# The first layer's experts in plain float32, tokens in groups of 32, experts sorted by load

### What does this kernel compute?

```python
def moe(h, w_router, b_router, w_e_gate, w_e_up, w_e_down):
    aff = jax.nn.sigmoid(jnp.matmul(h, w_router, preferred_element_type=jnp.float32))
    sel = aff + b_router.astype(jnp.float32)
    group_score = lax.top_k(sel.reshape(-1, N_GROUPS, EXPERTS_PER_GROUP), TOP_K)[0].sum(-1)
    g_idx = jnp.argmax(group_score, axis=-1)
    in_group = (jnp.arange(N_EXPERTS) // EXPERTS_PER_GROUP)[None, :] == g_idx[:, None]
    _, top_idx = lax.top_k(jnp.where(in_group, sel, -jnp.inf), TOP_K)
    w_top = jnp.take_along_axis(aff, top_idx, axis=-1)
    w_top = w_top / jnp.sum(w_top, axis=-1, keepdims=True)
    gates = jnp.einsum('nk,nke->ne', w_top,
                       jax.nn.one_hot(top_idx, N_EXPERTS, dtype=jnp.float32)).astype(h.dtype)
    y = jnp.zeros_like(h)
    for e in range(N_EXPERTS):
        he = jax.nn.silu(h @ w_e_gate[e]) * (h @ w_e_up[e])
        y = y + gates[:, e:e + 1] * (he @ w_e_down[e])
    return y
```

### What was edited?

The first layer's experts take raw chunks as plain float32; their splits and three products are gone, while the mixers keep theirs. An expert's tokens are taken in groups of 32, and each group is multiplied in four column tiles of PE, one for each quarter of the output columns; gate and up chunks of the same rows are streamed together. The experts are sorted by load on DVE (0 and 1 stay first), and get 4, 4, 4, then eight times 3, then five times 2 groups; SP reads the order from a register to address the weights. The ring has 24 raw chunks, 16 of them in the buffers of raw and split chunks, 8 in the former buffer of h. Results are scattered in quarter rows of 1 KB, one indirect DMA a group. The last expert's result stays on chip.

```diff
 CAP = (128, 64)
+GROUP = 32
+FIXED = 2
+GROUPS = (4, 4, 4) + 8 * (3,) + 5 * (2,)
+RING0 = 24
...
+def stream0():
+
+    order = []
+    for e in range(NE + 1):
+        if e < NE:
+            order += [(kind, e, m) for m in range(4) for kind in ("g", "u")]
+        if e:
+            order += [("d", e - 1, ch) for ch in range(4)]
+    return order
 
...
+    def q_slot(n):
+        k = n % RING0
+        if k < 8:
+            return ring16[:, (k + 4) % 8, :, :]
+        if k < 16:
+            return ring16[:, 8 + (k - 8) // 2 + 4 * (k % 2), :, :]
+        return ring_h[:, k - 16, :, :]
+
...
+            if i == 0:
+                for n, (kind, e, m) in enumerate(q_stream):
+                    if n < 4:
+                        if n == 0:
+                            sp.wait_ge(ada_used, 2 * AG * 4)
+                    elif n < 8:
+                        sp.wait_ge(lo_ready, nb - 8 + n + 1)
+                    elif n < 16:
+                        sp.wait_ge(w_used, nb - 4 + (n - 8) // 2 + 1)
+                    elif n == 16:
+                        wait_tile(sp, (i, "h2", 3, 1))
+                    elif n == 20:
+                        sp.wait_ge(h_out, 16 * len(tiles[i]))
+                        sp.wait_ge(rt_ord, 1)
+                    elif n >= RING0:
+                        sp.wait_ge(r_used, q_free[n - RING0])
+                    if (kind, m) == ("g", 0) and e >= FIXED:
+                        at_e = sp.value_load(order[0:1, e:e + 1], min_val=0, max_val=NE - 1)
+                        chosen_e = bass.ds(at_e, 1)
+                    elif e < FIXED:
+                        chosen_e = slice(e, e + 1)
+                    if kind == "d":
+                        sel_e = chosen_of[e]
+                        src = w_e_down[0, sel_e, m * P:(m + 1) * P, :].rearrange("a p (h n) -> p (a h) n", h=2)
                     else:
...
 
                 def fetch(e):
+                    rows = GROUP * GROUPS[e]
                     if e >= 2:
...
+                        pool.wait_ge(bank7_free, 1 + e // 4)
+                        pool.wait_ge(u_t, e - 1)
+                    pool.indirect_dma_start(xg[0:rows, e % 2, :], None, hbuf,
+                                            bass.IndirectOffsetOnAxis(ap=ids[0:rows, e:e + 1], axis=0),
                                             bounds_check=T - 1, oob_is_err=False).then_inc(e_in[e % 2], 16)
 
                 def store(e):
...
+                    pool.wait_ge(u_y, e + 1)
+                    pool.wait_ge(u_yb, wide_before(e + 1))
+                    for g in range(GROUPS[e]):
+                        pool.indirect_dma_start(yquarter, bass.IndirectOffsetOnAxis(ap=row4[:, e, g:g + 1], axis=0),
+                                                ytile[:, e % 2, g * (D // 4):(g + 1) * (D // 4)], None,
+                                                bounds_check=4 * ROWS - 1, oob_is_err=False).then_inc(e_out[i][e % 2], 16)
 
                 pool.wait_ge(h_out, 16 * len(tiles[i]))
                 wait_emptied(pool, (i, "ids", 0))
...
                 wait_emptied(pool, (i, "ids", 1))
                 for e in range(1, 4):
                     fetch(e)
...
                 pool.wait_ge(rt_loc, i + 1)
                 pool.wait_ge(pad_out, 16 * PADS)
...
+            def turn_tokens(e):
+                rows = GROUP * GROUPS[e]
+                pe.wait_ge(e_in[e % 2], 16 * (e // 2 + 1))
+                if e:
+                    pe.wait_ge(u_xa, e)
+                    pe.wait_ge(u_xb, e)
                 for k in range(KT):
                     d0 = (k // CK) * CK * P + k % CK
...
+                    m = pe.transpose(ps[:, 4 + k // 4, (k % 4) * rows:(k % 4 + 1) * rows],
+                                     xg[0:rows, e % 2, d0:d0 + CK * P - 1:CK], ident[0:rows, 0:rows])
+                m.then_inc(u_t, 1)
+
+            def into_hidden(e):
+                pe.wait_ge(u_xa, e + 1)
+                pe.wait_ge(u_xb, e + 1)
+                if e:
+                    pe.wait_ge(u_he, e)
+                for m_ in range(4):
+                    n = q_place[("g", e, m_)]
+                    for n_ in (n, n + 1):
+                        pe.wait_ge(q_in[n_ % RING0], q_value(n_))
+                    for k in range(CK):
+                        kt = CK * m_ + k
+                        for g in range(GROUPS[e]):
+                            for q in range(4):
+                                m = pe.matmul(ps[GROUP * q:GROUP * (q + 1), g // 2, (g % 2) * 2 * P:(g % 2 + 1) * 2 * P],
+                                              xT0[:, kt, GROUP * g:GROUP * (g + 1)], q_pair(n)[:, :, k, q * P:(q + 1) * P],
+                                              start=kt == 0 and g % 2 == 0, stop=kt == KT - 1, skip_group_check=True)
+                    m.then_inc(r_used, 1)
+
+            def turn_hidden(e):
+                pe.wait_ge(u_he, e + 1)
+                if e:
+                    pe.wait_ge(u_hc, e)
+                for g in range(GROUPS[e]):
+                    m = pe.transpose(ps[:, 6, g * P:(g + 1) * P], he0[:, g, :], ident)
+                m.then_inc(u_ht, 1)
+
+            def down(e):
+                pe.wait_ge(u_hc, e + 1)
+                if e:
+                    pe.wait_ge(u_y, e)
+                    pe.wait_ge(u_yb, wide_before(e))
                 for ch in range(4):
...
+                    n = q_place[("d", e, ch)]
+                    pe.wait_ge(q_in[n % RING0], q_value(n))
+                    if e == NE - 1:
+                        for q in range(2):
+                            m = pe.matmul(ps[HC * q:HC * (q + 1), 2, :], heT0[:, ch // 2, HC * (ch % 2):HC * (ch % 2 + 1)],
+                                          q_slot(n)[:, q, :], start=ch == 0, stop=ch == 3, skip_group_check=True)
+                    else:
+                        for g in range(GROUPS[e]):
+                            for q in range(4):
+                                m = pe.matmul(ps[GROUP * q:GROUP * (q + 1), 2 + g // 2, (g % 2) * 2 * P:(g % 2 + 1) * 2 * P],
+                                              heT0[:, g, GROUP * ch:GROUP * (ch + 1)],
+                                              q_slot(n)[:, q // 2, (q % 2) * 2 * P:(q % 2 + 1) * 2 * P],
+                                              start=ch == 0 and g % 2 == 0, stop=ch == 3, skip_group_check=True)
+                    m.then_inc(r_used, 1)
 
...
+                turn_tokens(0)
+                for e in range(NE):
+                    into_hidden(e)
+                    if e < len(LATER):
+                        later_ids(e)
+                    if e < NE - 1:
+                        turn_tokens(e + 1)
                     if e:
...
+                        down(e - 1)
+                    if e == NE - 2:
+                        pe.wait_ge(picked, 7)
+                        pe.wait_ge(bank7_free, 4)
+                        for t in range(4):
+                            m = pe.transpose(ps[:, 7, t * P:(t + 1) * P],
+                                             marked[:, t, :, :].rearrange("p q s -> p (q s)"), ident)
+                        m.then_inc(bank7_full, 1)
+                    turn_hidden(e)
+                down(NE - 1)
+                pe.wait_ge(bank7_free, 5)
+                pe.wait_ge(u_y, NE)
...
+            def gated0(e):
+                act.wait_ge(r_used, q_done("u", e))
+                if e:
+                    act.wait_ge(u_he, e)
+                act.activation(sg0[:, 0:GROUPS[e], :], by_group("g", GROUPS[e]), ACT.Silu).then_inc(u_sg, 1)
+
+            def result0(e):
+                act.wait_ge(r_used, q_done("d", e))
+                if e == NE - 1:
+                    act.activation(ylast[:, :], ps[:, 2, :], ACT.Copy).then_inc(u_y, 1)
+                    return
+                if e >= 2:
+                    act.wait_ge(e_out[i][e % 2], 16 * done_groups(e - 2))
+                act.activation(ytile[:, e % 2, 0:CW], ps[:, 2, :], ACT.Copy).then_inc(u_y, 1)
...
+        def sort_experts(step):
+
+            count = rank[:, 4, :]
+            if step == 1:
+                link(stt(sort_key[:, :], count, float(NE), cs(C_KE, NE), ALU.mult, ALU.add))
+                link(dve.tensor_scalar(sort_key[:, 0:FIXED], cs(C_KE, FIXED), 1.0e5, None, ALU.mult))
+                link(dve.tensor_tensor(perm[:, :, :], spread(sort_key[:, :].unsqueeze(1), [P, NE, NE]),
+                                       spread(sort_key[:, :].unsqueeze(2), [P, NE, NE]), ALU.is_gt))
+                link(dve.tensor_reduce(place_of_e[:, :], perm[:, :, :], AX.X, ALU.add))
+            elif step == 2:
+                link(dve.tensor_tensor(perm[:, :, :], spread(place_of_e[:, :].unsqueeze(1), [P, NE, NE]),
+                                       spread(cs(C_IOTA, NE).unsqueeze(2), [P, NE, NE]), ALU.is_equal))
+                link(dve.tensor_tensor(permuted[:, 0, :, :], perm[:, :, :], spread(cs(C_KE, NE).unsqueeze(1), [P, NE, NE]), ALU.mult))
```

(209 more changed lines are left out.)

311 lines of the change are left out of this document (102 added, 209 removed).

### Where does the old version spend its time?

One profiled execution on the slowest core, in us unless ns is written; L12 is line 12 of the kernel. 1 busy time (PEld: TensorE's weight loads), 2 busy tenths in 40 slices (PEclk: granted clock), 3 DMA queues, 4 the chain that ended last, 5 costly groups with the idle time before them and its releaser, 6 DMA issues.

```text
span 1497.4 us, 21622 instructions
## 1 busy us (share of the span) xinstructions
PE 1388.3 (93%) x8144; PEld 1054.0 (70%) x8144; DVE 797.8 (53%) x1319; ACT 668.0 (45%) x1105; POOL 170.0 (11%) x195
## 2 busy tenths in 40 slices
PE   4899999999998995899999996999998897999996
PEld 2777778885556874788888875998895696655652
DVE  2412354325774627899999976477338665111113
ACT  3632122234664316588888865563337643000001
POOL 5301110002320000041111111000000000000001
PEclk8899999999998996899999998999999998999997
DMA  9974564335872233699999985364331168999996
GB/s 372 339 274 141 194 237 158 86 98 196 255 225 85 87 110 139 205 399 382 402 381 371 370 320 181 99 189 147 99 125 59 68 226 318 415 415 415 415 415 253
DMA packets 117064, 361.92 MB, mean 242 GB/s; under 512 B 13938, under 2 KB 14259, under 8 KB 116338
## 3 DMA queue, kind: packets, MB, share of 16 engines
q1 hardware_dynamic: 91232, 272.81, 49.5%
q0 software_dynamic: 24992, 85.77, 15.9%
q10 hardware_dynamic: 754, 2.15, 0.4%
HBM read 341.38 MB, written 29.36 MB: 248 GB/s over the span
## 4 chain that ended last, share of the span: by engine, by line
PE 83%; DMA 7%; DVE 4%; ACT 4%; issue 1%; ACTq 0%; POOL 0%; SPq 0%; DVEq 0%; POOLq 0%
PE ps L602 19%; PE ps L604 18%; PE ps L603 18%; PE ps L1253 7%; PE ps L1275 3%; PE ps L880 3%; DMA w_raw<-in_w_ada 3%; PE ps L1056 2%; PE ps L1236 2%; PE ps L1033 2%; DMA ring<-in_w_e_down 1%; DMA ring_h<-in_w_e_down 1%; PE ps L1193 1%; PE ps L1044 1%; DMA w_raw<-in_w_in 1%
## 5 line engine op out<-in xcount | busy, mean ns | idle before, releaser
L598 DVE TENSOR_TENSOR w_lo<-w_raw,w_hi 128x1024 fp32r<-128x1024 f32 x224 | 270.4, 1222 | 318.9 <-ACT w_hi L594 317.4
L594 ACT ACTIVATE w_hi<-w_raw 128x1024 fp32r<-128x1024 f32 x224 | 235.7, 1058 | 332.4 <-PE ps L604 314.6
L602 PE MATMUL ps<-h_hi,w_hi 128*128 128x512 f32 (+1 forms) x704 | 249.4, 354 | 12.5 <-DVE h_lo L1772 6.9
L603 PE MATMUL ps<-h_lo,w_hi 128*128 128x512 f32 (+1 forms) x704 | 247.4, 351 | 0.0
L604 PE MATMUL ps<-h_hi,w_lo 128*128 128x512 f32 (+1 forms) x704 | 247.3, 351 | 0.0
L602 PEld LDWEIGHTS ps<-h_hi,w_hi 128*128 128x128 f32 x704 | 134.2, 191 | 35.0 <-DVE h_lo L1772 7.3
L604 PEld LDWEIGHTS ps<-h_hi,w_lo 128*128 128x128 f32 x704 | 134.1, 190 | 18.9
L603 PEld LDWEIGHTS ps<-h_lo,w_hi 128*128 128x128 f32 x704 | 134.2, 191 | 18.6
L598 DVE TENSOR_TENSOR w_lo_more<-w_raw,w_hi_more 128x1024 fp32r<-128x1024 f32 x96 | 114.3, 1220 | 3.6
L594 ACT ACTIVATE w_hi_more<-w_raw 128x1024 fp32r<-128x1024 f32 x96 | 100.9, 1060 | 21.9 <-PE ps L604 18.4
L565 POOL DMA_DIRECT2D w_raw<-in_w_ada x84 | 60.3, 727 | 337.5 <-PE ps L880 332.6
(11 more groups left out here) (325 smaller groups left out, 2552.2 us busy)
## 6 DMA issues: line engine op xcount, KB each, us to landing
w_raw<-in_w_ada POOLq DMA_DIRECT2D x84, 512.0 KB, 5.4
w_raw<-in_w_e_gate SPq DMA_DIRECT2D x64, 512.0 KB, 5.4
w_raw<-in_w_e_up SPq DMA_DIRECT2D x64, 512.0 KB, 7.5
w_raw<-in_w_e_down SPq DMA_DIRECT2D x64, 512.0 KB, 6.6
w_raw<-in_w_in SPq DMA_DIRECT2D x56, 512.0 KB, 3.8
ring<-in_w_e_up SPq DMA_DIRECT2D x40, 512.0 KB, 15.0
w_raw<-in_w_gate SPq DMA_DIRECT2D x32, 512.0 KB, 4.8
ring<-in_w_e_down SPq DMA_DIRECT2D x32, 512.0 KB, 15.3
```

The source lines that it names most:

```text
L594: act.activation(whi(n), raw[:, slot(n), :, :], ACT.Copy).then_inc(hi_ready, 1)
L598: dve.tensor_tensor(wlo(n), raw[:, slot(n), :, :], whi(n).bitcast(F32), ALU.subtract).then_inc(lo_ready, 1)
L602: pe.matmul(acc, sh, mh, start=first, stop=False, skip_group_check=True)
L603: pe.matmul(acc, sh, ml, start=False, stop=False, skip_group_check=True)
```

### How long did it take before?

| what | us |
|---|---|
| time, median of 3 runs (1496.97 to 1503.3) | 1500.64 |
| span of the profiled execution | 1497.4 |
| PE busy | 1388.3 |
| DVE busy | 797.8 |
| ACT busy | 668.0 |

### What was predicted before the run?

Transfers were to bound the first layer's experts: 235 us from near 602 to 837, plus a 5 us tail and 8 us of imperfect overlap, gives 850 against 901.4. Saving about 50 us gave 1452 us, range 1438 to 1484.

### Faster or slower?

The edit cost 0.7% of the run time.

The changed kernel takes 1509.65 us (median, 1505.35 to 1514.29) against 1500.64 us: 1.007 of the kernel before, with a 95% interval of 1.0047 to 1.0092. It is slower by about 9 us, or 0.7%, where about 50 us less were forecast. Its profiled execution has a span of 1507.8 us, against 1497.4.

A forecast was written before the change was run, and what follows sets the result against it.

The forecast's parts named there:

- That DVE and ACT leave the path: First layer's experts: removing every split of an expert weight and the three products takes DVE and ACT off the path.
- the price of a narrow matmul, 60 to 80 ns: First layer's experts on PE: 2,184 narrow matmuls at 60 to 80 ns each, 130 to 175 us of matmuls.
- The better overlap: Narrow matmuls on PE: four column tiles might overlap better than two, giving 60 to 80 ns instead of 112 ns.
- a sum at 112 ns, 279 us: PE's work in the first layer's experts would be 279 us if each narrow matmul took 112 ns.
- The transfers become the bound: First layer's expert stage: 88 MB of weights and about 8 MB of token rows at 411 GB/s take 235 us.
- PE starts near 602: Start of the first layer's expert stage: near 602 us, with the end of the transfers near 837.
- the sort adds 1 or 2 us: Sorting the experts by load adds 1 or 2 us, inside the time already counted.
- The end of the stage: Behind the first layer's expert transfers: a tail of 5 us and some 8 us of imperfect overlap, ending at 850.

### Why was the prediction wrong?

**The main cause.** Plain float32 in narrow matmuls saved PE almost nothing, and PE set the length of the expert stage (from the first expert product to the combination of the results). So the stage gained 19.4 us and not 50. The stretches around it then cost 29.8 us: 7.5 us at its start, 14.2 us at its end and 8.1 us in the rest of the kernel. At the start the preloaded weights ran ahead of the token rows that the first expert waits for. With one wait that holds the first down weights back until the first gather has landed, the kernel took 1498.09 us, 0.9997 of the kernel before, instead of 1509.65 us, 1.007. Even there the stage was 23.3 us shorter than before and the span only 1.8 us, as the end still took 14.1 us more and the rest of the kernel 8.8 us more.

**That DVE and ACT leave the path: right.** Their busy times fell from 797.8 and 668.0 us to 566.2 and 455.8 us. Inside the stage PE waits for them 1.9 us in all.

**The step that failed: the price of a narrow matmul, 60 to 80 ns.** The prediction took a row of the second layer, 48 matmul records in 5.40 us, as 48 matmuls of 112 ns. A plain float32 call leaves two records. The second layer's gate and up have 16 x 32 = 512 calls in the code and 560 + 256 + 208 = 1024 records in the trace. In two column tiles a call therefore took 225 ns, and in four it takes 111 ns. The better overlap that the prediction hoped for did come, twofold, but from 225 and not from 112. At 111 ns the 2,184 calls cost 242 us instead of 130 to 175; the trace has PE busy with them for 252 us, the first 10 us of it at a granted clock of 0.70. The split form cost 72 products for an expert, which start 0.227 us apart: 16.4 us, or 262 us in all. So the change took about 20 us from PE's matmuls, nearly what the stage gained. An expert with four groups needs 192 calls, or 21.3 us, more than before; one with three 16.0 us; only one with two, 10.7 us, is clearly cheaper. With the moving columns halved, a record took 29.5 ns instead of 56, which shows that the columns streamed are what a call costs.

The prediction also gave a sum at 112 ns, 279 us, and the stage took 286. That is nearness by coincidence: the 112 ns was half of a call in two tiles, and happens to be a whole call in four.

The Trainium skill, "FP8 and Floating Point Precision", section "TensorE Precision Notes", says that true float32 takes four passes through the array. An estimate from it: four passes of 256 columns, at one column a cycle of 2.4 GHz, are 427 ns in one tile, and a quarter of that is 107 ns. The trace agrees, with 111 ns. The Trainium skill, "TensorE: Matmul & The Clock Gate", section "Part 3: Packing small matmuls — row/col tiling", has matmuls in different column tiles run at the same time, 2.38 times as fast with three of them. The trace agrees on the overlap, with 225 ns in two tiles and 111 ns in four.

**"The transfers become the bound", 235 us: wrong.** PE stayed the bound. In the whole stage it waited 2.2 us for weights, the first time at 877 us, 16 us before the stage's end. An expert with four groups took 25.0 us (its hidden rows turned at 625.99, the next one's at 650.94), while its 6.3 MB of weights and 0.5 MB of token rows need an estimated 17.4 us at 392 GB/s. In that time the ring was full: from 640 to 680 us the DMA engines were busy for 0.77 of the time, as SP waited for PE to free places. An expert with three groups took 17.4 us, all of it PE's own work (15.8 us of products and 1.6 us of transposes). That is also about what its bytes need at 392 GB/s, so from 720 us on both were full. One with two groups took 12.6 us, less than its transfers need, and lived on the lead of 24 chunks, which lasted until 877 us. With PE's products cut to two groups in every expert, PE waited 37 us for weights and the stage took 261.4 us. So the transfers' own bound is at most that. In this run 98.8 MB moved in the stage, at a mean of 378 GB/s and of 390 from 640 us on, where the prediction had 96 MB at the second layer's 411.

**"PE starts near 602" and "the sort adds 1 or 2 us": the sort is small, the start is not.** PE started at 607.12. The sort's operations ahead of the second list of row numbers take about 3 us of DVE. But PE's first product came 23.4 us after the rank matmul, which gives each token its place in its expert's list, instead of 15.9. Four chunks of down weights, 2 MB, are issued at 583.48 us, in the same microseconds as the 2 MB of token rows (583.04 to 586.13). The rows' transfers took a median of 6.9 us to landing instead of 3.0, and the first gather went out at 596.31 us instead of 586.61; the transposes that wait for its rows began 8 us later instead of 5, beside four more chunks. With the down weights held back the rows took 3.1 us, the gather went out at 589.46 us, and the first product came 14.4 us after the rank matmul. The Trainium skill, "DMA: Bandwidth & Descriptors", section "Queues, rings and completion order", says that a DMA engine goes round between the queues that have work. The trace agrees: rows and weights moved together, and the rows, half of the bytes, landed in about twice the time.

**The end of the stage: left out of the sum.** The prediction took everything behind the stage as unchanged. In the kernel before, PE still had the last expert's products while the scatter and the gathers of results ran. From the last scattered result to the combination's first transposes it took 15.7 us, and they began 6.6 us after PE began the last expert's share of the combination. After the change the same chain took 23.0 us (886.7 to 909.68), and the transposes began 16.5 us after that share: two scatters instead of one, with 6.0 us to landing instead of 2.6. The transposes and sums that follow took 12.0 us instead of 7.7, all of it with PE busy, at a granted clock of 0.56 instead of 0.81, after PE had stood idle for 12.6 us instead of 3.8. Holding the second layer's weights back brought the transposes 5.3 us nearer, and PE then waited 5.35 us for ACT: the kernel took 1508.8 us, no gain.

**What stays open.** All six traces of kernels with the change reach the rank matmul at 581.8 to 586.8 us, against 580.06 in the one trace of the kernel before. Of the 3.7 us in the changed kernel 2.7 are there at the first product of the first layer (44.09 us instead of 41.36), after transfers at 386 to 388 GB/s instead of 412 to 413 from 10 to 30 us. From the last sums of squares to the second layer's rank matmul the changed kernel took 341.7 us instead of 336.5, and 341.2 to 341.4 with either wait or both, though the change leaves that part as it was; in the 100 us from 185 us after the sums on, the granted clock was 0.93 and 0.90 where it had been 1.00 and 0.93. The stage's own length was 286.05 us in the changed kernel and 282.2 to 283.0 with either wait or both; from 640 to 680 us the granted clock was 0.96 in the first and 1.00 in the others. No run isolates any of this, nor how much of the longer chain at the stage's end comes from the second scatter and how much from the other transfers.

### What carries over to other kernels?

Count the calls of one row in the code before a rate is read from its xN: a form that leaves two records for a call halves every price taken from it. Plain float32 in column tiles pays only where an expert has few tokens; here three groups of 32 cost PE as much as the three products on 128 rows. A preload is not free because its buffer is: if it is issued beside the small transfer on which everything waits, hold it back by one wait until that has landed.

### What did the runs show of the hardware?

- Four column tiles of 32 share PE in plain float32 without a visible cost of their weight loads: 55.5 ns a record of 256 columns, 29.5 ns a record of 128, each with its own weight load of 32 columns. In two column tiles of 64 a record of 256 columns took 112 ns.
- 2 MB of token rows took 6.9 us (median to landing) when 2 MB of weights were issued in the same 3 us, and 3.1 us when the weights were held back.
- A wait before a row of small operations can cost more than its own length: after 12.6 us of idle time PE took 12.0 us, at a granted clock of 0.56, for work that took it 7.7 us at 0.81 after 3.8 us of idle time.
- With PE loaded far less (half the columns), the granted clock fell to 0.69 in the window from 800 to 840 us, while the DMA engines stayed full at 396 GB/s, the rate that the kernel with two groups had there (397).
